# Dependency names by token segment, and output projection by token tile beside the FFN norms, in a two-layer hybrid decoder step

## The chip, the cores and the metric

One Trainium2 chip, eight cores. Every core runs the same program on its own slice of the tokens; there is no exchange between the cores. The metric is the device time of the slowest core in microseconds (us).

Engines are named as in the profile: PE (TensorE), ACT (ScalarE), DVE (VectorE), POOL (GpSimd) and SP (SyncE). PE multiplies, ACT and DVE read the results out of the eight accumulator banks, SP issues input and output transfers, and POOL issues all weight loads.

## The reference

A step over 8192 prompt tokens and 256 sample tokens through two layers. Layer 0 mixes tokens by a gated short convolution, layer 1 by sliding-window attention; both add a cross-attention into 256 memory tokens. Cut to what matters here:

```python
for i in range(DEPTH):                                   # 2 layers, D_MODEL 2048, D_FF 5632
    mkv = rmsnorm(mem_prompt, norm_mem[i]) @ w_mem_kv[i] # memory keys and values
    hp, hs = rmsnorm(xp, norm_mix[i]), rmsnorm(xs, norm_mix[i])
    # op, os_ = concat([token mixer(h), cross_attention(qm, mk, mv)]) @ w_out
    xp, xs = xp + op, xs + os_
    xp = xp + swiglu(rmsnorm(xp, norm_ffn[i]), w_gate[i], w_up[i], w_down[i])
    xs = xs + swiglu(rmsnorm(xs, norm_ffn[i]), w_gate[i], w_up[i], w_down[i])
y_prompt, y_sample = rmsnorm(xp, norm_final), rmsnorm(xs, norm_final)
```

The inputs and weights are float32. Weights are cast to bfloat16 on their way into the on-chip memory.

## The kernel before

**Layout.** A core holds 1186 token columns: 2 and 128 columns of the tokens ahead of its own (halo), 1024 prompt columns and 32 sample columns. The residual `xT` (region `RX`, float32) and the mixer's output `mixT` (region `RA`, bfloat16) are stored as 16 chunks of 128 features by 1186 columns. Work runs in three token tiles: `T0` is 0 to 512, 512 to 1024, 1024 to 1186 (162 columns); `T1m`, in the projection and FFN of layer 1, is 130 to 642, 642 to 1154, 1154 to 1186 (32 columns). They are called tile 0, 1 and 2 below.

**What sets the order.** The program is written as a list of items, and every engine runs its instructions in the order in which the items record them. `Prog.op` finds the waits: each operation names the pieces of memory that it reads and writes, and it waits for the last operation that touched a piece of the same name in a conflicting way. `View.r` makes those names: a region is cut into blocks of `gran` bytes, 1024 in `RX` and 512 in `RA`, whatever is stored in it. A chunk row of `mixT` has 2372 bytes, so blocks run across the edges of tiles and of chunks.

**Region RA is used several times over.** In the first 230 us it holds, instead of `mixT`, two input buffers `xs[0]` and `xs[1]` (8192 bytes each, at byte 0 and at byte 8192), the memory tokens `memT` (from byte 16384, 16 rows of 1024 bytes) and two small output buffers `stg[0]` and `stg[1]` (1024 bytes each, from byte 32768). All of these begin at a multiple of 512. At the end it holds the final norm's output `yTf`.

**The start.** `load_T` takes 128 token rows: one SP transfer of 1 MB into `xs[0]` or `xs[1]` by turns, 16 PE transposes, four evictions. There are 14 of them: ten for the tokens (`xe`) and, for each layer, two for the memory tokens (`mem`). They are interleaved with `mem_kv` of both layers: a norm of `memT` and four weight blocks, which write `o_mkv` through `stg[0]` and `stg[1]`. In PE's order: mem, mem, xe, norm, xe, block, block, xe, block, xe, block, xe; then mem, mem, xe, norm, xe, block, block, xe, block, xe, block, xe. A last small load, `sconv`, again goes through `xs[0]`.

**Norms.** `norm_tile` makes 16 squares on ACT into two small buffers `xsq` by turns, sums them by 16 PE matmuls with a matrix of ones (`onesb`), takes the root on ACT and the reciprocal on DVE into one buffer `rr`, and scales the 16 chunks on DVE by 16 scalar_tensor_tensor operations.

**Output projection and FFN.** `out_proj` goes over eight weight blocks of 2048 by 256 (1024 KB each in bfloat16); each block is used for all three tiles, 16 matmuls for each of two output chunks and each tile, and DVE adds the result to `xT`. Then `ffn` runs the three norms, and after them 11 groups of four gate/up blocks and two down blocks.

**Weights.** Four slots (`NS = 4`). The load of an item's block is recorded three items ahead, right behind the item that used the slot last; POOL waits there until PE is done with that item. Items without a block (norms) don't move the loads on.

Of the kernel before, what the change touches and what calls it, by code (L numbers as in the profile page):

```python
# [136 lines left out]


class Reg:

    def __init__(self, P, name, nbytes, gran=512):
        self.name = name
        self.gran = gran
        self.nbytes = nbytes
        self.t = P.sb(name, [128, nbytes // 2], BF16)


class View:
# [46 lines left out]
def build():  # L195
# [117 lines left out]
    def item(comp, ld=None):  # L313
        items.append((ld, comp))
# [752 lines left out]
```

How the kernel before makes its waits and increments, by code:

```python
        def run(eng_name, eh):  # L87
            waited = {}
            for o in ops:
                if o["eng"] != eng_name:
                    continue
                need = {}
                for j in o["deps"]:
                    p = ops[j]
                    key = ("d", p["dma"]) if p["dma"] is not None else ("e", p["eng"])
                    if p["sv"] > need.get(key, 0):
                        need[key] = p["sv"]
                for key, v in need.items():
                    if waited.get(key, 0) >= v:
                        continue
                    waited[key] = v
                    sem = dsem[key[1]] if key[0] == "d" else esem[key[1]]
                    eh.wait_ge(sem, v)
                if o["fn"] is None:
                    continue
                ins = o["fn"](eh)
                if o["dma"] is not None:
                    if not isinstance(ins, (list, tuple)):
                        ins = [ins]
                    assert len(ins) == o["ndma"], (len(ins), o["ndma"])
                    for x in ins:
                        x.then_inc(dsem[o["dma"]], 16)
                elif o["sig"]:
                    ins.then_inc(esem[eng_name], 1)
```

## Time and profile before

| | |
|---|---|
| time, median of 2 runs | 3906.22 us (3904.82 to 3907.61) |
| time of the profiled execution | 3912.08 us |
| its span, slowest core (core 2) | 3910.5 us; the other cores 3870.0 to 3906.7 us |
| PE busy | 3402.1 us, 87% of the span |
| PE weight loads (PEld) | 1775.2 us, 45% |
| DVE busy | 1468.5 us, 38% |
| ACT busy | 704.2 us, 18% |
| POOL busy | 453.5 us, 12% |
| bytes that the DMA engines moved | 293.63 MB, mean 75 GB/s |
| HBM read | 541.74 MB |

The page cuts the span into 40 slices of 98 us. PE's busy tenths are `5578885488899999699998898988889999999995`: PE is nearly full in the FFN of layer 0 (992 to 2090 us) and of layer 1 (2850 to 3790 us), and has gaps at the start (slices 1 to 3), in the convolution (slices 3 to 8), around the norms and in the last 120 us. Bytes moved count the bfloat16 side of a weight load; HBM reads count its float32 side, which is twice as large.

### The profile page before, as it was taken

The numbers are of one execution on the slowest core, as the hardware profiler recorded it, in microseconds if no ns is written. First come the engines' busy times: TensorE is split into PE (matmuls) and PEld (weight loads), VectorE is DVE, ScalarE is ACT, GpSimd is POOL, SyncE is SP. The second block draws the span as 40 slices with busy tenths as digits, with TensorE's granted clock in tenths as the row PEclk, the third lists the DMA queues.
The fourth block names the chain that finished last, engine by engine and source line by source line (L and its number), as shares of the span: only waits on it lengthen the run. The fifth ranks groups of instructions, "written<-read, shape, count | busy, mean of one in ns | idle before, by whom it ended". The sixth has DMA issues, their size and how long they took to land.

```text
span 3910.5 us, 60972 instructions; the slowest of 8 cores (3870.0 to 3910.5 us)
## 1 busy us (share of the span) xinstructions
PE 3402.1 (87%) x20902; PEld 1775.2 (45%) x21228; DVE 1468.5 (38%) x3563; ACT 704.2 (18%) x2085; POOL 453.5 (12%) x538
## 2 busy tenths in 40 slices
PE   5578885488899999699998898988889999999995
PEld 3433334444455555355554355554344444444442
DVE  2222322233333333133334367874333333333334
ACT  1110212122100000000001356663200000000003
POOL 0012222201011111111100010000101111111100
PEclk7779897788999999899998898757899999999996
DMA  9779999945356666456664762703646766676632
GB/s 151 130 74 124 101 120 113 130 69 54 44 65 65 66 67 68 49 65 65 66 71 63 93 87 37 93 2 41 63 49 72 75 76 69 72 76 69 74 44 89
DMA packets 716034, 293.63 MB, mean 75 GB/s; under 512 B 523844, under 2 KB 690180, under 8 KB 712982
## 3 DMA queue, kind: packets, MB, share of 16 engines
q0 software_dynamic: 708896, 263.22, 62.8%
q1 hardware_dynamic: 6840, 26.50, 2.1%
q8 instruction: 180, 2.95, 0.3%
q14 instruction: 118, 0.97, 0.1%
HBM read 541.74 MB, written 12.12 MB: 142 GB/s over the span
## 4 chain that ended last, share of the span: by engine, by line
PE 77%; DMA 11%; DVE 5%; issue 3%; ACT 3%; POOL 1%; ACTq 0%; SPq 0%; DVEq 0%; another core or an unknown queue 0%; POOLq 0%
PE bank L317 75%; DMA sb_slot<-conv_w_in 7%; PE bank L320 2%; ACT sb_rb L323 2%; DVE sb_ra L332 2%; DMA sb_ra<-xe 2%; DMA sb_rb<-cmk 1%; DVE sb_rb L420 1%; ACT sb_ptr L323 1%; DVE sb_rb L332 1%; DMA sb_ra<-mem 1%; DVE sb_st L475 0%; DVE sb_ra L347 0%; DMA sb_rc<-cwk 0%; POOL sb_slot L341 0%
## 5 line engine op out<-in xcount | busy, mean ns | idle before, releaser
L317 PE MATMUL bank<-sb_ra,sb_slot 128*128 128x512 bf16 (+2 forms) x9796 | 1597.0, 320 | 29.9 <-DVE sb_ra L332 19.2
L317 PE MATMUL bank<-sb_rb,sb_slot 128*128 128x512 bf16 (+4 forms) x7001 | 1233.2, 331 | 139.3 <-DMA sb_slot<-conv_w_in 109.6
L317 PEld LDWEIGHTS bank<-sb_ra,sb_slot 128*128 128x128 bf16 x9984 | 804.3, 97 | 820.8 <-issue 31.8
L317 PEld LDWEIGHTS bank<-sb_rb,sb_slot 128*128 128x128 bf16 x7136 | 617.0, 100 | 711.0 <-issue 184.1
L326 DVE TENSOR_TENSOR sb_rx<-sb_rx,bank 128x512 f32<-128x512 f32 (+2 forms) x1152 | 616.6, 544 | 352.9 <-PE bank L317 311.6
L326 DVE TENSOR_TENSOR sb_rb<-sb_rc,bank 128x512 bf16<-128x512 f32 (+2 forms) x264 | 143.7, 544 | 1206.0 <-PE bank L317 1206.0
L323 ACT ACTIVATE sb_rc<-bank 128x512 f32<-128x512 f32 (+7 forms) x363 | 169.4, 468 | 2200.1 <-PE bank L317 2061.0
L341 POOL DMA_DIRECT2D sb_slot<-w_gate x88 | 100.8, 1146 | 1179.3 <-PE bank L317 1179.3
L320 PE MATMUL bank<-sb_ident,sb_ra 128*128 128x128 f32 (+3 forms) x380 | 78.5, 375 | 112.9 <-DMA sb_ra<-xe 69.6
L317 PE MATMUL bank<-sb_rb,sb_onesb 128*128 128x512 bf16 (+4 forms) x269 | 108.1, 416 | 76.6 <-ACT sb_rb L323 71.0
L323 ACT ACTIVATE sb_rb<-sb_rx 128x512 bf16<-128x512 f32 (+3 forms) x240 | 115.3, 513 | 328.2 <-PE bank L317 287.6
L323 ACT ACTIVATE sb_er<-bank,sb_st 128x257 bf16<-128x257 f32 (+3 forms) x388 | 172.0, 443 | 3.6 <-DVE sb_st L484 1.7
L323 ACT ACTIVATE sb_ptr<-bank 128x256 bf16<-128x256 bf16 (+2 forms) x484 | 138.7, 286 | 179.9 <-DVE sb_st L484 59.6
L475 DVE TENSOR_REDUCE sb_st<-bank 128x1 f32<-128x257 f32 (+3 forms) x388 | 152.7, 394 | 5.8 <-PE bank L317 1.2
L317 PE MATMUL bank<-sb_ptr,sb_rc 128*128 128x128 bf16 (+1 forms) x712 | 107.5, 225 | 37.0 <-ACT sb_ptr L323 33.0
L341 POOL DMA_DIRECT2D sb_slot<-conv_w_in x96 | 109.8, 1146 | 221.3 <-PE bank L317 178.8
L329 DVE TENSOR_SCALAR sb_pr<-sb_er,sb_st 128x256 bf16<-128x256 bf16 (+2 forms) x388 | 117.4, 303 | 42.7 <-DVE sb_st L484 1.4
L320 PEld LDWEIGHTS bank<-sb_ident,sb_ra 128*128 128x128 f32 (+3 forms) x380 | 64.7, 198 | 125.8 <-issue 124.5
L320 PE MATMUL bank<-sb_identb,sb_pr 128*128 128x128 bf16 (+2 forms) x776 | 113.4, 219 | 3.7 <-DVE sb_pr L329 1.2
L341 POOL DMA_DIRECT2D sb_slot<-w_down x44 | 32.9, 748 | 710.2 <-PE bank L317 710.2
L317 PE MATMUL bank<-sb_rc,sb_ra 64*128 64x256 bf16 (+2 forms) x356 | 105.4, 297 | 6.2 <-ACT sb_er L323 3.1
L317 PE MATMUL bank<-sb_slot,sb_rb 128*128 128x256 bf16 (+1 forms) x544 | 88.9, 307 | 22.6 <-DVE sb_rb L332 22.5
(74 smaller groups left out, 1425.7 us busy)
## 6 DMA issues: line engine op xcount, KB each, us to landing
sb_slot<-w_gate POOLq DMA_DIRECT2D x88, 512.0 KB, 9.2
sb_slot<-w_up POOLq DMA_DIRECT2D x88, 512.0 KB, 11.2
sb_slot<-w_down POOLq DMA_DIRECT2D x44, 1024.0 KB, 8.7
sb_slot<-conv_w_in POOLq DMA_DIRECT2D x72, 512.0 KB, 18.9
sb_slot<-attn_w_in POOLq DMA_DIRECT2D x30, 1024.0 KB, 9.8
sb_slot<-conv_w_in POOLq DMA_DIRECT2D x24, 1024.0 KB, 23.9
sb_ra<-xe SPq DMA_DIRECT2D x9, 1024.0 KB
sb_slot<-w_mem_kv POOLq DMA_DIRECT2D x8, 1024.0 KB, 22.3
```

Source lines behind the costliest of these rows:

```text
L317: P.op("pe", lambda e: e.matmul(out, lhsT=lhsT, rhs=rhs, start=start, stop=stop), r=r, w=w)
L320: P.op("pe", lambda e: e.transpose(out=out, in_=in_, identity=idn), r=r, w=w)
L323: P.op("act", lambda e: e.activation(out=out, in_=in_, func=func, **kw), r=r, w=w)
L326: P.op(eng, lambda e: e.tensor_tensor(out=out, in0=in0, in1=in1, op=op), r=r, w=w)
L329: P.op(eng, lambda e: e.tensor_scalar(out=out, in0=in0, scalar1=s1, scalar2=None, op0=op0), r=r, w=w)
L332: P.op("dve", lambda e: e.scalar_tensor_tensor(out=out, in0=in0, scalar=scalar, in1=in1, op0=op0, op1=op1), r=r, w=w)
L341: P.op(eng, lambda e: [e.dma_start(out=o, in_=i) for o, i in pairs], r=r, w=w, dma=key, ndma=len(pairs))
L420: P.op("dve", lambda e: e.reciprocal(out=rr.ap[:, :n], in_=rr.ap[:, :n]), r=rr.r(), w=rr.r())
L475: P.op("dve", lambda e: e.tensor_reduce(out=stt[:nq, 1:2], in_=sin, axis=AX.X, op=ALU.max, negate=True), r=sres_in, w=sres)
```

## The change

Three edits, in two parts.

**Names.** `RX` and `RA` are no longer cut into equal blocks. A name is now a chunk (4 x 1186 bytes in `RX`, 2 x 1186 in `RA`) and one of 16 column segments of it, whose bounds `BND` are the bounds of the tiles and of the 128-column attention blocks. Two operations on different tiles, or on different chunks, of `xT` or `mixT` no longer share a name. The views `xs`, `memT`, `stg` and `yTf` in `RA` get their names from the same segments.

**Order.** `out_proj` and the norm loop at the head of `ffn` are replaced by `out_proj_and_norm`: projection of tile 0 with all eight blocks, then of tile 1 with all eight, then norm 0, projection of tile 2 with all eight, norm 1, norm 2. Each weight block is loaded three times in each layer, 24 loads instead of 8.

```diff
+BND = [0, 2, 130, 258, 386, 512, 514, 642, 770, 898, 1024, 1026, 1154, 1162, 1170, 1178, 1186]
...
+    def names(self, lo, hi):
+        if not self.colbytes:
+            g = self.gran
+            return ["%s%d" % (self.name, i) for i in range(lo // g, (hi - 1) // g + 1)]
+        cs = self.colbytes * TOK
+        out = []
+        for c in range(lo // cs, (hi - 1) // cs + 1):
+            ca = (max(lo, c * cs) - c * cs) // self.colbytes
+            cb = (min(hi, (c + 1) * cs) - c * cs + self.colbytes - 1) // self.colbytes
+            for k in range(len(BND) - 1):
+                if BND[k] < cb and BND[k + 1] > ca:
+                    out.append("%s%d_%d" % (self.name, c, k))
+        return out
...
-                for i in range(lo // g, (hi - 1) // g + 1):
-                    names.add("%s%d" % (self.reg.name, i))
+                names.update(self.reg.names(lo, hi))
...
-    RX = Reg(P, "rx", 16 * TOK * 4, gran=1024)
+    RX = Reg(P, "rx", 16 * TOK * 4, colbytes=4)
-    RA = Reg(P, "ra", 16 * TOK * 2)
+    RA = Reg(P, "ra", 16 * TOK * 2, colbytes=2)
...
+    def out_proj_and_norm(W, l, TL):
+        out_proj_tile(W, *TL[0])
+        out_proj_tile(W, *TL[1])
+        ffn_norm(l, *TL[0])
+        out_proj_tile(W, *TL[2])
+        ffn_norm(l, *TL[1])
+        ffn_norm(l, *TL[2])
...
-        for (a, b) in TL:
-            norm_tile(lambda c, a=a, b=b: xT.ap[:, c, a:b], lambda c, a=a, b=b: xT.r(c, (a, b)), b - a, 2 + l,
-                      lambda c, a=a, b=b: mixT.ap[:, c, a:b], lambda c, a=a, b=b: mixT.r(c, (a, b)))
...
-        out_proj(cwout)
+        out_proj_and_norm(cwout, 0, T0)
...
-        out_proj(awout, T1m)
+        out_proj_and_norm(awout, 1, T1m)
```

`out_proj_tile(W, a, b)` is `out_proj` for one tile, and `ffn_norm(l, a, b)` is one pass of the norm loop.

**PE, output projection of layer 0.** `sb_ra` is `mixT`, `sb_slot` a weight slot, `sb_rb` with `sb_onesb` a norm's sums, and the last size is the tile's column count. Before, from the last output chunk to the first FFN block:

```order
L317 MATMUL bank<-sb_ra,sb_slot 128x512 x32
L317 MATMUL bank<-sb_ra,sb_slot 128x162 x16
L317 MATMUL bank<-sb_rb,sb_onesb 128x512 x32
L317 MATMUL bank<-sb_rb,sb_onesb 128x162 x16
L317 MATMUL bank<-sb_ra,sb_slot 128x512 x64
L317 MATMUL bank<-sb_ra,sb_slot 128x162 x32
```

Of the change, the whole projection and the first FFN block:

```order
L337 MATMUL bank<-sb_ident,sb_oconvT 10x128 x12
L334 MATMUL bank<-sb_ra,sb_slot 128x512 x512
L334 MATMUL bank<-sb_rb,sb_onesb 128x512 x16
L334 MATMUL bank<-sb_ra,sb_slot 128x162 x256
L334 MATMUL bank<-sb_rb,sb_onesb 128x512 x16
L334 MATMUL bank<-sb_rb,sb_onesb 128x162 x16
L334 MATMUL bank<-sb_ra,sb_slot 128x512 x64
L334 MATMUL bank<-sb_ra,sb_slot 128x162 x32
```

The 256 matmuls of tile 2 now stand together, behind norm 0's sums, and the sums of norms 1 and 2 stand between them and the FFN.

**SP, the first input loads.** `mem` and `xe` go to `xs[0]` and `xs[1]` by turns; `s_pe`, `s_act`, `s_dve` are counts of the engines, `d_` counts of transfers. Before:

```order
L341 DMA sb_ra<-mem 128x2048 x2
L341 DMA sb_ra<-xe 128x2048 [waits s_pe,d_9]
L341 DMA sb_ra<-xe 128x2048 [waits d_10,s_pe]
L341 DMA o_mkv<-sb_ra 128x256 [waits s_dve] x4
L341 DMA sb_ra<-xe 128x2048 [waits s_pe,d_9]
```

Of the change:

```order
L358 DMA sb_ra<-mem 128x2048
L358 DMA sb_ra<-mem 128x2048 [waits s_pe,d_9,s_act]
L358 DMA sb_ra<-xe 128x2048 [waits s_pe,d_10]
L358 DMA sb_ra<-xe 128x2048 [waits s_pe,d_9,s_act,s_dve]
L358 DMA o_mkv<-sb_ra 128x256 [waits s_dve] x4
L358 DMA sb_ra<-xe 128x2048 [waits d_10,s_pe]
```

The second load now waits for PE, and the fourth for ACT and DVE as well; each of them also waits for the transfer just ahead of it (`d_9` and `d_10` are the counts of `xs[0]` and `xs[1]`) where it waited for the one before that.

**DVE, the copies into the output buffers.** The two copies of a `mem_kv` block, into `stg[0]` and `stg[1]`; `d_11` and `d_12` count the transfers out of them. One pair of before and one of the change, with the eviction of a token load behind it:

```order
L347 COPY sb_ra<-bank 128x256 [waits d_11,s_pe,s_dve]
L347 COPY sb_ra<-bank 128x256 [waits s_dve,d_12,s_pe]
L347 COPY sb_rx<-bank 128x4x128 [waits s_pe,s_dve]
L347 COPY sb_rx<-bank 128x4x128 [waits s_dve,s_pe]
L347 COPY sb_ra<-bank 128x4x128 [waits s_pe] x4
```

```order
L364 COPY sb_ra<-bank 128x256 [waits s_dve,d_12,s_pe]
L364 COPY sb_ra<-bank 128x256 [waits s_dve,d_11,s_pe]
L364 COPY sb_rx<-bank 128x4x128 [waits s_pe] x2
L364 COPY sb_ra<-bank 128x4x128 [waits s_pe] x2
L364 COPY sb_ra<-bank 128x4x128 [waits s_dve,s_act,s_pe]
```

The copy into one buffer now waits for the transfer out of the other.

## Rows read from the trace of the kernel before

**Rows 1.** Timeline, PE, start: start us, us, instruction, count [idle before <-releaser].

```profile
29.64 3.65 PE L320 MATMUL bank<-sb_ident,sb_ra 128*128 128x128 f32 x16 [7.64 <-DMA sb_ra<-xe]
...
44.50 9.62 PE L317 MATMUL bank<-sb_rb,sb_slot 128*128 128x256 bf16 x32
...
109.30 3.59 PE L320 MATMUL bank<-sb_ident,sb_ra 128*128 128x128 f32 x16 [7.64 <-DMA sb_ra<-xe]
...
139.83 9.50 PE L317 MATMUL bank<-sb_rb,sb_slot 128*128 128x256 bf16 x32
```

**Rows 2.** Timeline, SP's queue, the same stretch.

```profile
19.60 2.80 SPq L341 DMA_DIRECT2D sb_ra<-xe  x2
...
102.74 0.34 SPq L341 DMA_DIRECT2D sb_ra<-xe  x1
103.24 10.07 SPq L341 DMA_DIRECT2D sb_ra<-mem  x2
```

**Rows 3.** Chain that ended last, in order of time: start us, us, what.

```profile
3.44 12.24 DMA sb_ra<-mem
```

**Rows 4.** Timeline, DVE, start: memory norm's reciprocal and scaling, one block's two copies.

```profile
41.83 1.75 DVE L420 RECIPROCAL sb_rb<-sb_rb 128x256 f32<-128x256 f32 x1 [7.75 <-ACT sb_rb L323]
43.77 6.42 DVE L332 SCALAR_TENSOR_TENSOR sb_rb<-sb_ra,sb_gvec,sb_rb 128x256 bf16<-128x256 f32 x16 [0.18 <-DVE sb_rb L420]
...
83.20 0.42 DVE L347 COPY sb_ra<-bank 128x256 f32<-128x256 f32 x1 [1.79 <-PE bank L317]
85.08 0.42 DVE L347 COPY sb_ra<-bank 128x256 f32<-128x256 f32 x1 [1.46 <-PE bank L317]
```

**Rows 5.** DMA issues: what, engine, count, KB each, median us to landing.

```profile
sb_slot<-attn_w_out POOLq DMA_DIRECT2D x8, 1024.0 KB, 10.5
...
o_mkv<-sb_ra SPq DMA_DIRECT2D x16, 128.0 KB, 1.9
```

**Rows 6.** Timeline, PE, projection, norms and FFN start of layer 0.

```profile
818.52 21.77 PE L317 MATMUL bank<-sb_ra,sb_slot 128*128 128x512 bf16 x118 [0.22 <-issue]
...
947.11 0.59 PE L317 MATMUL bank<-sb_rb,sb_onesb 128*128 128x512 bf16 x2
...
960.75 1.01 PE L317 MATMUL bank<-sb_rb,sb_onesb 128*128 128x512 bf16 x2 [2.74 <-ACT sb_rb L323]
...
975.63 0.52 PE L317 MATMUL bank<-sb_rb,sb_onesb 128*128 128x162 bf16 x2 [3.43 <-ACT sb_rb L323]
...
991.88 20.34 PE L317 MATMUL bank<-sb_ra,sb_slot 128*128 128x512 bf16 x102 [9.44 <-DVE sb_ra L332]
```

**Rows 7.** The same of layer 1.

```profile
2686.57 33.81 PE L317 MATMUL bank<-sb_ra,sb_slot 128*128 128x512 bf16 x201 [0.31 <-DVE sb_ra L347]
...
2804.95 0.59 PE L317 MATMUL bank<-sb_rb,sb_onesb 128*128 128x512 bf16 x2
...
2848.46 21.85 PE L317 MATMUL bank<-sb_ra,sb_slot 128*128 128x512 bf16 x115 [9.37 <-DVE sb_ra L332]
```

**Rows 8.** Timeline, DVE, norm 1 of layer 0.

```profile
975.36 3.35 DVE L420 RECIPROCAL sb_rb<-sb_rb 128x512 f32<-128x512 f32 x1 [1.14 <-ACT sb_rb L323]
978.82 10.69 DVE L332 SCALAR_TENSOR_TENSOR sb_ra<-sb_rx,sb_gvec,sb_rb 128x512 bf16<-128x512 f32 x16
```

**Rows 9.** Timeline, POOL, first tile of layer 1's input projection.

```profile
2152.94 1.14 POOL L341 DMA_DIRECT2D sb_slot<-attn_w_in  x1 [5.95 <-PE bank L317]
...
2187.24 1.14 POOL L341 DMA_DIRECT2D sb_slot<-attn_w_in  x1 [5.51 <-PE bank L317]
```

**Rows 10.** Stretches: us, busy us of PE, PEld, DVE, ACT, POOL, PEclk, DMA share, GB/s.

```profile
640.00:760.00 120.00, 52.76 (x484) 49.64 (x482) 25.49 (x89) 16.11 (x53) 33.07 (x76) 0.72 1.28 124
...
946.00:992.00 46.00, 21.84 (x66) 6.14 (x65) 30.93 (x40) 24.93 (x50) 2.29 (x2) 0.57 0.25 24
...
2150.00:2160.00 10.00, 9.95 (x47) 4.51 (x47) 0.69 (x1) 1.20 (x2) 1.47 (x2) 1.00 1.14 141
...
2180.00:2190.00 10.00, 9.95 (x47) 4.53 (x47) 0.69 (x1) 1.07 (x2) 2.29 (x2) 1.00 1.24 145
```

More of the change, by code:

```diff
@@ L136, in emit, with __init__ @@
         self.es.close()
+BND = [0, 2, 130, 258, 386, 512, 514, 642, 770, 898, 1024, 1026, 1154, 1162, 1170, 1178, 1186]
 class Reg:
-    def __init__(self, P, name, nbytes, gran=512):
+    def __init__(self, P, name, nbytes, gran=512, colbytes=0):
         self.name = name
@@ L144, in __init__ @@
         self.nbytes = nbytes
+        self.colbytes = colbytes
         self.t = P.sb(name, [128, nbytes // 2], BF16)
+    def names(self, lo, hi):
[11 more added lines that the diff above has]
+        return out
 class View:
@@ L652, in cache_prep, with out_proj_tile, comp, ffn_norm @@
             DMA("sp", [(owvs_d[s, 0:120, :], cwv[s, 8:128, :])], [], ["owvs%d" % s], "owvs%d" % s)
+    def out_proj_tile(W, a, b):
+        for db in range(8):
+            def comp(s, db=db):
+                Ws = s_in[s]
+                for dd in range(2):
+                    d = 2 * db + dd
+                    bt, br = bank()
+                    mm16(bt[:, :b - a], br, lambda kc: Ws.ap[:, kc, dd * 128:(dd + 1) * 128], lambda kc: mixT.ap[:, kc, a:b],
+                         lambda kc: Ws.r() + mixT.r(kc, (a, b)))
+                    TT("dve", xT.ap[:, d, a:b], xT.ap[:, d, a:b], bt[:, :b - a], ALU.add, xT.r(d, (a, b)) + [br], xT.r(d, (a, b)))
+            item(comp, win(W, db * 256))
+    def ffn_norm(l, a, b):
+        norm_tile(lambda c, a=a, b=b: xT.ap[:, c, a:b], lambda c, a=a, b=b: xT.r(c, (a, b)), b - a, 2 + l,
+                  lambda c, a=a, b=b: mixT.ap[:, c, a:b], lambda c, a=a, b=b: mixT.r(c, (a, b)))
+    def out_proj_and_norm(W, l, TL):
[5 more added lines that the diff above has]
+        ffn_norm(l, *TL[2])
     def ffn(l, TT_=None, mid=None):
         TL = TT_ or T0
-        for (a, b) in TL:
-            norm_tile(lambda c, a=a, b=b: xT.ap[:, c, a:b], lambda c, a=a, b=b: xT.r(c, (a, b)), b - a, 2 + l,
-                      lambda c, a=a, b=b: mixT.ap[:, c, a:b], lambda c, a=a, b=b: mixT.r(c, (a, b)))
         sgn = [0]
```

## The prediction

> **What bounds the kernel now.** The spans of the cores come first: all eight are within 1% of each other, so one core's trace stands for all; it is that of core 2, the slowest. The page's busy shares and slices then say that PE is the bound, 87% of the span, with holes in a few stages. So I read stretch by stretch, and only those that the change touches.
>
> At the start, the timelines of PE and SP side by side show PE waiting for token loads: 7.64 us ahead of one load's transposes, and again ahead of another's [rows 1]. The two loads issued together from 19.60 show what two buffers are for: the second comes in while PE is still at the work of the first [rows 2].
>
> At the output projections, PE runs without a gap from 818.52 to 947.11 (128.6 us) in layer 0 and from 2686.57 to 2804.95 (118.4 us) in layer 1. Then it has the norms' hole: the FFN begins at 991.88 and at 2848.46, so 44.8 and 43.5 us pass in the norms [rows 6, 7]. In 946 to 992 PE's granted clock is 0.57 of full and the DMA engines are at a quarter [rows 10]. These two holes, 88 us, are all that the new order can win. From the projection's start to the FFN's start a layer now takes 173.4 and 161.9 us.
>
> The new order uses a 1024 KB block for one tile only. There is a stage that already does so: the first tile of layer 1's input projection, 32 matmuls of 512 columns for each block. There POOL issues six loads from 2152.94 to 2187.24, one in 6.86 us, each after a wait for PE [rows 9]. PE is busy 9.95 of 10 us, and the DMA engines move 141 to 145 GB/s at a share of 1.14 to 1.24 [rows 10]. So PE needs 6.86 us for an item, and a load (1.05 MB) takes 7.2 to 7.4 us where they follow each other; I take 7.4. The lag of 0.5 us an item is covered there by the loads issued ahead.
>
> **The start: names (a loss).** The new names in `RA` are 16 segments of chunks of 2372 bytes, but `xs`, `memT` and `stg` lie at multiples of 512 and 1024 bytes. Byte 8192, where `xs[1]` begins, is column 538 of chunk 3, inside the segment 514 to 642: both buffers own its name. Byte 16384 is column 1076 of chunk 6, inside 1026 to 1154: `xs[1]` and the first row of `memT` share it. The two `stg` buffers share one as well. The built order shows the waits. So a token load can start only when the one just before it has been transposed, and the load into `xs[1]` behind the first memory norm only when that norm's first chunk is scaled.
>
> Price. A load takes 6.6 us from issue to landing (102.74 to 109.30) up to 10.0 (19.60 to 29.64) [rows 1, 2]; loads that follow one another alone should be near the lower end, I take 7.5. Transposes take 3.65 [rows 1].
>
> First group (mem, mem, xe, norm, xe, block). The first mem load came after 12.24 us beside the second [rows 3]; alone I take 10, so landed at 13.4 and transposed at 17.1. The second: 17.1 + 7.5 + 3.65 = 28.2. The first xe: 39.4. The norm: from the end of an xe's transposes to the reciprocal now 8.5 us (33.29 to 41.83), to the first chunk scaled 2.3 more [rows 1, 4], so 50.2. The next xe: 50.2 + 7.5 + 3.65 = 61.4. The block's first half, now stretched to 9.62 us by the scaling beside it, ran to 54.1 [rows 1]; it would now run at 3.7 us and end at 65.1. Loss 11 us.
>
> Second group. Before, from the xe load that landed at 109.30 (transposed 112.9) to the same half block's end at 149.3 [rows 1]. Now: mem 124.1, mem 135.2, xe 146.4, then 8.5 to the reciprocal, 1.75 for it, 6.42 for the scaling [rows 4], 163.1 at the earliest, the next xe coming in beside it. Loss 14 us.
>
> The `stg` copies: the second copy of a block waits for the transfer out of the first, 0.42 + 1.9 us and its issue, 2.5 to 2.7, where it now comes 1.88 us after [rows 4, 5]; 0.8 us, and SP issues the next xe behind it, six times: 5 us. `sconv`, the last small load, is issued behind the last transposes instead of beside them: about the 1.9 us of a small transfer and its issue [rows 5], 3 us.
>
> Sum 33 us. With 6.6 us a load and 3 less for the rest it is 24; with 10 us a load it is 33 + 6 x 2.5 = 48. Nothing hides it: the convolution behind it starts with all four slots full in either case, and then waits for weights, so it begins and ends later by as much.
>
> Elsewhere the finer names take away DVE's waits for its own additions (972 of them in the built order). DVE is 38% busy and PE doesn't run into it in the FFN, whose slices stand at 9 tenths; I cost it at nothing, a few us of gain at most. At the end `yTf` chunks share names with their neighbours: a transpose waits for one more scaling, 0.67 us (10.69 / 16 [rows 8]), two passes; left out.
>
> **The new order, layer 0.** Time runs from the projection's first matmul, with four blocks in the slots. Tiles 0 and 1: 16 items of 6.86 us, 109.8 us. Norm 0's squares wait for PE to use the two `xsq` buffers, and PE, in order, comes there only now: its sums take what they take today, 947.11 to 958.0 (960.75 less 2.74 idle) [rows 6], 10.9 us. So the overlap does not hide the sums, it hides root, reciprocal and scaling. Now 120.7.
>
> Tile 2: its matmuls are the rest of today's projection, 128.6 - 109.8 = 18.8 us, 2.35 an item. But its eight blocks are loads 17 to 24. Load 5 is issued when item 1 is done, at 6.9, and lands 10.5 later [rows 5], at 17.4; each further one 7.4 later: load 16 at 98.8 (needed at 102.9), load 20 at 128.4, load 24 at 158.0. Tile 2 ends at 160.4 instead of 139.5, at either clock.
>
> Norms 1 and 2: sums 11.4 us (960.75 to 972.2) and 6.8 (975.63 to 982.4) [rows 6], between them a root, 0 to 2.7 us, I take 1.5: 180.1. There the FFN starts on tile 0. Norm 1's reciprocal and scaling (3.35 and 10.69 [rows 8]) end about 15 us after its sums, just when PE comes to tile 1 (1.5 + 6.8 + 6.9). The FFN's first blocks queue behind load 24 and are here by then. 180.1 against 173.4: 6.7 us slower.
>
> **Layer 1.** Tile 2 has 32 columns: 118.4 - 109.8 = 8.6 us of matmuls [rows 7], 1.1 an item, so it ends at 159.1. Norm 2's sums are at most 5.5 us (today's three norms to 2839.1 take 34.2 us, layer 0's 35.3). 159.1 + 11.4 + 1.5 + 5.5 = 177.5 against 161.9: 15.6 us slower.
>
> **One rule weighed.** The interval of loads carries both terms, and the trace gives 7.2 to 7.4 us where loads follow each other [rows 10]. The Trainium skill, "DMA: Bandwidth & Descriptors", section "Bandwidth", gives a core about 358 GB/s from HBM when its pair streams too; a block is read as 2.1 MB of float32, so an estimate from that page is 5.9 us. By it load 24 would come at 151.2 (load 21, issued at 123.1, plus 10.5 and three more), 6.8 earlier in each layer, and the time 14 us less. The row is slower than the page, and the row decides.
>
> **Sum.** 33 + 6.7 + 15.6 = 55 us. On the profiled execution's 3912.1 us that is 3967; it stands 6 us above the median of the runs, 3906, so I forecast 3961 us, 1.4% slower.
>
> **The rivals.** *Loads slower with all cores in the projection.* It is a place where every load is pressed, and all eight cores come there within some tens of us. For it: in 640 to 760 the DMA engines gave 124 GB/s at a share of 1.28 [rows 10], 8.5 us for a block. Against: in that stage two blocks of three are loaded as two halves with rows half as long (`win2`), which the projection's are not. At 8.5 us load 24 lands 20.9 us later, twice, so 97 us in all, 4003, slower by 2.5%. It passes 2% (78 us) from an interval of 8.0 us. Chance 0.17.
>
> *The start's loss does not arrive,* because the delayed stretch is taken up by the convolution's own wait for weights. For it: PE waits there. Against: slots can't be filled further ahead. 3906 + 22 = 3928. Chance 0.10.
>
> *The overlap does what it says:* tile 2's blocks are there in time. Then each layer ends at 120.7 plus its matmuls and sums: 159.2 and 147.7, 14 us less each; with the start 3911. It needs load 24 some 20 us earlier than any row lets it come. Chance 0.07. With the start free as well, 3878, still within 2%; to be faster by 2% the holes of 88 us would have to go almost whole. Chance 0.03.
>
> *The forecast's own case,* 3938 to 3984, has 0.63. A time above 3984 is slower by over 2%, below 3828 faster; 2% is about what a measurement of this kernel can tell from no change. Faster 0.03, same 0.80, slower 0.17. The range for 8 in 10 is 3922 to 4000: it leaves out the full overlap below and the loads at conv-like speed above.
>
> **What would show it.** Right: PE's transposes at the start each stand behind a load issued after the transposes before; the first FFN matmul comes later after the projection's start in both layers; PE waits for `conv_w_out` and `attn_w_out` in tile 2 and nowhere in tiles 0 and 1; the sums of norm 0 are still a gap of some 11 us. Wrong: POOL's issues in tile 0 further apart than 6.9 us, PE waiting for blocks before tile 2, or the convolution's first matmuls no later than now.

## The result and the profile after

The change makes the kernel slower: 4028.75 us against 3906.22 us, a ratio of 1.0314 with a 95% interval of 1.0283 to 1.0345. The forecast had the sign right and less than half of the size: 3961 us, with a range that ended at 4000. Ratios here and below are over undisturbed executions, each against the kernel before on the same chip.

The profiled execution has a span of 4014.8 us on its slowest core, 104.3 us more than before. Lines of code are shifted by 17 (L317 is now L334, L320 L337, L332 L349, L347 L364). Three stretches make up these 104.3 us: the start 56.8 us, layer 0 from the projection's start to the FFN's start 20.4 us, layer 1 the same 27.0 us.

**The start.** PE's timeline (start us, us, instruction, count, idle before and who ended it):

```profile
16.43 3.65 PE L337 MATMUL bank<-sb_ident,sb_ra 128*128 128x128 f32 x16 [16.43 <-DMA sb_ra<-mem]
30.54 3.51 PE L337 MATMUL bank<-sb_ident,sb_ra 128*128 128x128 f32 x16 [10.46 <-DMA sb_ra<-mem]
44.31 3.45 PE L337 MATMUL bank<-sb_ident,sb_ra 128*128 128x128 f32 x16 [10.26 <-DMA sb_ra<-xe]
...
68.00 3.66 PE L334 MATMUL bank<-sb_rb,sb_slot 128*128 128x256 bf16 x32
...
157.96 3.65 PE L337 MATMUL bank<-sb_ident,sb_ra 128*128 128x128 f32 x16 [5.07 <-DMA sb_ra<-mem]
166.82 3.64 PE L337 MATMUL bank<-sb_ident,sb_ra 128*128 128x128 f32 x16 [5.21 <-DMA sb_ra<-xe]
...
181.57 9.54 PE L334 MATMUL bank<-sb_rb,sb_slot 128*128 128x256 bf16 x32 [0.20 <-DVE sb_rb L349]
...
270.78 0.59 PE L334 MATMUL bank<-sb_rb,sb_onesb 128*128 128x512 bf16 x1 [1.47 <-ACT sb_rb L340]
```

The first three loads now come one by one, the second and the third each some 10 us behind the transposes of the one ahead. In the second group it is 5 us (5.07 and 5.21). What differs is what else the DMA engines carry (no run tests it apart): from 20.0 to 30.5, the time of the second load, they move as much for POOL's first weight blocks (q0) as for the load itself (q1), while from 153 to 158 they move the load alone. A row of this view has the queue, its packets, MB and share of the 16 engines; the first two are of 20.0 to 30.5, the third of 153 to 158:

```profile
q0 software_dynamic: 2055, 1.04, 83.2%
q1 hardware_dynamic: 144, 1.05, 33.2%
...
q1 hardware_dynamic: 144, 1.05, 57.3%
```

The first half block ends at 71.7 where it ended at 54.1, the second group's at 191.1 where it ended at 149.3 [rows 1], and the convolution norm's first sums come at 270.78 where they came at 213.99. So the delay is 17.5, then 41.8, then 56.8 us. And there is a wait that the kernel before doesn't have, in the view of the transfers out to `o_mkv` (who waited: us, times; then the time from issue to landing), and below it two of DVE's copies in the first blocks (a row's bracket is its wait):

```profile
  DVE sb_ra L364: 40.3, 8
...
DMA to landing us min/median/max: 1.8/4.4/9.5
```

```profile
82.43 0.42 DVE L364 COPY sb_ra<-bank 128x256 f32<-128x256 f32 x1 [5.95 <-DMA o_mkv<-sb_ra]
88.33 0.42 DVE L364 COPY sb_ra<-bank 128x256 f32<-128x256 f32 x1 [5.47 <-DMA o_mkv<-sb_ra]
```

The eight copies that wait for a store wait 5 us each on average, not the fraction of a microsecond of the forecast.

**The projections.** PE's timeline of layer 0, whose projection begins at 876.24, and of tile 2 in layer 1, whose projection begins at 2759.14 (the last row of each, the FFN's start, is cut by the end of the view):

```profile
992.70 0.59 PE L334 MATMUL bank<-sb_rb,sb_onesb 128*128 128x512 bf16 x2
...
1003.60 10.57 PE L334 MATMUL bank<-sb_ra,sb_slot 128*128 128x162 bf16 x128
1020.51 3.90 PE L334 MATMUL bank<-sb_ra,sb_slot 128*128 128x162 bf16 x32 [6.35 <-DVE sb_rx L343]
...
1036.01 4.48 PE L334 MATMUL bank<-sb_ra,sb_slot 128*128 128x162 bf16 x32 [3.35 <-DMA sb_slot<-conv_w_out]
1046.59 4.48 PE L334 MATMUL bank<-sb_ra,sb_slot 128*128 128x162 bf16 x32 [6.10 <-DMA sb_slot<-conv_w_out]
...
1070.04 5.33 PE L334 MATMUL bank<-sb_ra,sb_slot 128*128 128x512 bf16 x13
```

```profile
2902.53 1.01 PE L334 MATMUL bank<-sb_ra,sb_slot 128*128 128x32 bf16 x32 [5.73 <-DMA sb_slot<-attn_w_out]
...
2917.63 1.02 PE L334 MATMUL bank<-sb_ra,sb_slot 128*128 128x32 bf16 x32 [7.61 <-DMA sb_slot<-attn_w_out]
2928.88 1.01 PE L334 MATMUL bank<-sb_ra,sb_slot 128*128 128x32 bf16 x32 [10.23 <-DMA sb_slot<-attn_w_out]
...
2948.01 2.29 PE L334 MATMUL bank<-sb_ra,sb_slot 128*128 128x512 bf16 x5 [0.22 <-issue]
```

Norm 0's sums are still a gap, 992.70 to 1003.60. PE waits for a block twice in tile 1 of layer 0 as well (2.14 and 1.70 us), where the forecast had no wait. Then tile 2 waits for its blocks, as foreseen, but two things are later than forecast. Its fifth block, load 21, is taken up 144.3 us after the projection's start (1020.51) and 143.4 in layer 1 (2902.53), where the forecast's chain has it at 135.8. (The row at 1020.51 names DVE; by the trace's landing times load 21 landed at 1020.27, so both ended that wait.) And the eighth block comes 10.6 us after the seventh in layer 0 and 11.3 us in layer 1, where the forecast had 7.4. POOL's timeline of layer 0 shows what was issued when:

```profile
1008.00 1.14 POOL L358 DMA_DIRECT2D sb_slot<-conv_w_out  x1 [13.20 <-PE bank L334]
...
1014.97 1.14 POOL L358 DMA_DIRECT2D sb_slot<-conv_w_out  x1 [1.30 <-PE bank L334]
1024.97 1.14 POOL L358 DMA_DIRECT2D sb_slot<-w_gate  x1 [8.86 <-PE bank L334]
1026.10 1.15 POOL L358 DMA_DIRECT2D sb_slot<-w_up  x1
1033.27 1.14 POOL L358 DMA_DIRECT2D sb_slot<-w_gate  x1 [6.02 <-PE bank L334]
```

Load 21 is the row at 1008.00, 131.8 us after the projection's start. It goes into the slot of load 17, the first block of tile 2, so POOL waits for PE to be done with that block, and PE comes to it only behind norm 0's sums. Meanwhile the DMA engines run dry: 29 GB/s (the last number of the row) from 1005 to 1011. In layer 1 they don't, with 142 GB/s from 2876 to 2882; there the loads up to 20 had already fallen behind (load 20 taken up at 136.7, forecast 128.4).

```profile
1005.00:1011.00 6.00, 6.00 (x78) 6.00 (x76) 5.02 (x4) 1.80 (x4) 1.91 (x2) 0.87 0.27 29
```

Load 24 is the row at 1014.97; the FFN's first halves go out behind it. By the sizes of the trace's packets (512 bytes for the projection's blocks, 256 for `w_gate` and `w_up`) the engines began with the FFN's blocks before load 24 was done: between 1040.0 and 1046.2 they carried 2349 packets of 256 bytes and the last 401 of 512.

Three of PE's waits over the whole span, by what they were for (total us, times, longest):

```profile
PE bank L337 <- DMA sb_ra<-xe: 113.8, 9, 19.4
...
PE bank L334 <- DMA sb_slot<-attn_w_out: 38.8, 8, 10.2
...
PE bank L334 <- DMA sb_slot<-conv_w_out: 17.1, 5, 6.1
```

The wait for `xe` was 69.6 us before; the kernel before has none for `attn_w_out` and `conv_w_out`.

### The profile page after: what moved, and what is told of

Its sections match the earlier page's. It is cut to its first block, busy times and chain, and to the rows that moved or that the text cites. A ratio compares the mean times of both kernels' runs of the same rounds, so it can differ in the third digit from the quotient of the medians.

```text
span 4014.8 us, 60286 instructions; the slowest of 8 cores (3984.0 to 4014.8 us)
## 1 busy us (share of the span) xinstructions
PE 3418.7 (85%) x20912; PEld 1793.1 (45%) x21228; DVE 1445.8 (36%) x3563; ACT 703.0 (18%) x2085; POOL 489.1 (12%) x570
## 4 chain that ended last, share of the span: by engine, by line
PE 74%; DMA 15%; DVE 4%; issue 3%; ACT 3%; POOL 1%; ACTq 0%; SPq 0%; DVEq 0%; another core or an unknown queue 0%; POOLq 0%
PE bank L334 72%; DMA sb_slot<-conv_w_in 6%; PE bank L337 2%; DMA sb_ra<-xe 2%; ACT sb_rb L340 2%; DMA sb_slot<-attn_w_out 2%; DMA sb_slot<-conv_w_out 1%; DMA sb_rb<-cmk 1%; DMA o_mkv<-sb_ra 1%; DVE sb_rb L437 1%; DMA sb_ra<-mem 1%; DVE sb_ra L349 1%; ACT sb_ptr L340 1%; DVE sb_rb L349 1%; DVE sb_st L492 1%
## 5 line engine op out<-in xcount | busy, mean ns | idle before, releaser
L334 PE MATMUL bank<-sb_ra,sb_slot 128*128 128x512 bf16 (+2 forms) x9808 | 1611.7, 322 | 72.7 <-DMA sb_slot<-attn_w_out 38.8
L334 PE MATMUL bank<-sb_rb,sb_slot 128*128 128x512 bf16 (+4 forms) x7001 | 1236.7, 332 | 130.6 <-DMA sb_slot<-conv_w_in 97.5
L334 PEld LDWEIGHTS bank<-sb_ra,sb_slot 128*128 128x128 bf16 x9984 | 815.2, 98 | 866.8 <-issue 81.0
L334 PEld LDWEIGHTS bank<-sb_rb,sb_slot 128*128 128x128 bf16 x7136 | 622.5, 100 | 700.4 <-issue 177.4
L343 DVE TENSOR_TENSOR sb_rx<-sb_rx,bank 128x512 f32<-128x512 f32 (+2 forms) x1152 | 593.3, 542 | 381.3 <-PE bank L334 380.8
L337 PE MATMUL bank<-sb_ident,sb_ra 128*128 128x128 f32 (+3 forms) x380 | 82.1, 387 | 179.2 <-DMA sb_ra<-xe 113.8
L334 PE MATMUL bank<-sb_rb,sb_onesb 128*128 128x512 bf16 (+4 forms) x267 | 105.8, 411 | 69.0 <-ACT sb_rb L340 64.3
L337 PEld LDWEIGHTS bank<-sb_ident,sb_ra 128*128 128x128 f32 (+3 forms) x380 | 67.9, 205 | 193.2 <-issue 192.1
L334 PE MATMUL bank<-sb_ptr,sb_rc 128*128 128x128 bf16 (+1 forms) x712 | 107.5, 225 | 37.0 <-ACT sb_ptr L340 32.8
L337 PE MATMUL bank<-sb_identb,sb_pr 128*128 128x128 bf16 (+2 forms) x776 | 113.1, 219 | 3.9 <-DVE sb_pr L346 1.4
L437 DVE RECIPROCAL sb_rb<-sb_rb 128x512 f32<-128x512 f32 (+4 forms) x17 | 41.2, 2425 | 196.0 <-ACT sb_rb L340 196.0
L334 PE MATMUL bank<-sb_rc,sb_ra 64*128 64x256 bf16 (+2 forms) x356 | 105.4, 297 | 6.0 <-ACT sb_er L340 3.2
```

Of the source, the lines that this page charges most:

```text
L334: P.op("pe", lambda e: e.matmul(out, lhsT=lhsT, rhs=rhs, start=start, stop=stop), r=r, w=w)
L337: P.op("pe", lambda e: e.transpose(out=out, in_=in_, identity=idn), r=r, w=w)
L343: P.op(eng, lambda e: e.tensor_tensor(out=out, in0=in0, in1=in1, op=op), r=r, w=w)
L437: P.op("dve", lambda e: e.reciprocal(out=rr.ap[:, :n], in_=rr.ap[:, :n]), r=rr.r(), w=rr.r())
```

## The experiments

One table serves all. Each profiled run has the records of all eight cores, and the columns are medians over the eight, in us: the convolution norm's first sums from the span's start (start), and the FFN's first matmul counted from the projection's first matmul (layers). In the kernel before that FFN matmul stands alone and PE then waits 9.4 us for DVE's scaling [rows 6, 7], so its 164.9 and 151.9 are too good by some 10 us. The ratio is to the kernel before, by time.

| kernel | start | layer 0 | layer 1 | ratio, 95% interval |
|---|---|---|---|---|
| before | 210.3 | 164.9 | 151.9 | 1 |
| the change | 268.0 | 191.4 | 187.6 | 1.0314 (1.0283 to 1.0345) |
| e5, the change again | 262.4 | 187.4 | 182.3 | 1.0277 (1.0244 to 1.0309) |
| e1, names only | 265.3 | 164.2 | 152.4 | 1.0153 (1.0131 to 1.0175) |
| e2, order only | 205.6 | 203.3 | 192.6 | 1.0223 (1.0202 to 1.0244) |
| e3, buffers apart | 206.2 | 190.2 | 184.6 | 1.0152 (1.0129 to 1.0175) |
| e6, only `stg` apart | 241.3 | 186.3 | 179.9 | 1.0214 (1.0191 to 1.0238) |
| e10, names only, apart | 201.5 | 164.1 | 151.9 | 0.9979 (0.9937 to 1.0021) |
| e4, FFN load held | 264.0 | 181.1 | 180.0 | 1.0226 (1.0208 to 1.0245) |
| e8, held and apart | 201.9 | 180.7 | 178.9 | 1.0089 (1.0054 to 1.0123) |
| e11, two passes, apart | 204.9 | 162.2 | 150.2 | 0.9967 (0.9921 to 1.0013) |
| e9, sums within | 204.5 | 148.0 | 134.4 | 0.9881 (0.9822 to 0.9940) |

The first two rows are the profiles of the section above. e1 to e4 ran on one chip, e5 to e8 on a second, e9 to e11 on a third. e7 is the kernel of e11 (207.2, 161.3 and 148.7 us); the ratio of e11 stands for both. e5 shows what a chip is worth: the same program has each stretch 4 to 6 us shorter there, and 0.4% less loss.

### The two parts apart

e1 is the change without the new order:

```diff
         TL = TT_ or T0
+        for (a, b) in TL:
+            ffn_norm(l, a, b)
...
-        out_proj_and_norm(cwout, 0, T0)
+        out_proj(cwout)
...
-        out_proj_and_norm(awout, 1, T1m)
+        out_proj(awout, T1m)
```

> The new names with the projection and the norms of before. Theory A (the two parts add up, as the two traces read): the start is late by 57 us (conv norm's first sums at about 271 us instead of 214), the layers take their 173 and 162 us, so 3963 us, 1.4% slower than before. Rival B (the start's delay is taken up in the convolution's own wait for weights): within 10 us of before. Rival C (the finer names also give something back in the FFN, where DVE's waits for its own additions are gone): 3940 or less although the start is late by 57.

e2 is the change without the new names:

```diff
-    RX = Reg(P, "rx", 16 * TOK * 4, colbytes=4)
+    RX = Reg(P, "rx", 16 * TOK * 4, gran=1024)
-    RA = Reg(P, "ra", 16 * TOK * 2, colbytes=2)
+    RA = Reg(P, "ra", 16 * TOK * 2)
```

> The new order with the names of before. Theory A (the two parts add up): start as before, layers 194 and 189 us, so 3953 us, 1.2% slower than before. Rival D (the old names tie tile 2 to norm 0: the 512-byte blocks run across the edges of tiles, so tile 2's matmuls wait for norm 0's scaling, their slots come free late and the last blocks land later): about 10 us more in each layer, 3973 us, 1.7% slower; PE would then wait for DVE's scaling right behind norm 0's sums.

The names alone cost 1.5%, and all of it is the start: 265.3 against 210.3, while the layers are those of before. The order alone costs 2.2% with a start like that of before. So two separate losses, and B falls: nothing takes up the late start. C, 3940 us or less, is not reached: e1 loses about 59 us (51 to 68) by time, where C has 34 at most. A smaller gain stays open; e10 comes back to it.

D holds, and is dearer than expected. PE's timeline of e2 behind norm 0's sums in layer 0:

```profile
909.44 0.59 PE L334 MATMUL bank<-sb_rb,sb_onesb 128*128 128x512 bf16 x2
...
927.16 0.29 PE L334 MATMUL bank<-sb_ra,sb_slot 128*128 128x162 bf16 x1 [7.20 <-DVE sb_ra L349]
927.72 0.30 PE L334 MATMUL bank<-sb_ra,sb_slot 128*128 128x162 bf16 x1 [0.26 <-DVE sb_ra L349]
...
936.33 9.87 PE L334 MATMUL bank<-sb_ra,sb_slot 128*128 128x162 bf16 x114 [0.37 <-DVE sb_ra L349]
```

Tile 2 and norm 0 share no data, but share names: 7.20 us for the first scaled chunk, and then one matmul per scaling. Its slots come free later, and so do the blocks behind. Against e3, which has the same order and start with the new names, e2 is longer by 13 and 8 us in the two layers and by 10 us behind each of the two FFN starts (there the first 32 matmuls take 18.7 and 18.6 us, in e3 9.2 and 8.9): some 40 us in these stages, 0.7% (28 us) by time, that the finer names save in this order. That is why the change loses 3.1% and not the 3.8% that e1 and e2 add up to.

### The start

e3 moves the four buffers of region `RA` so that none shares a segment with another:

```diff
-    xs = [View(RA, 8192 * i, (D,), F32) for i in range(2)]
-    memT = View(RA, 16384, (16, 256), F32)
-    stg = [View(RA, 32768 + 1024 * i, (256,), F32) for i in range(2)]
+    xs = [View(RA, 4 * 2 * TOK * i, (D,), F32) for i in range(2)]
+    memT = View(RA, 8 * 2 * TOK, (16, 256), F32)
+    stg = [View(RA, 15 * 2 * TOK + 1028 * i, (256,), F32) for i in range(2)]
```

(`mstg`, used once ahead of them, goes to chunk 15 as well.)

> The change with xs[1], memT and the two stg buffers moved to places where no two of them own a segment together (xs[1] at the start of chunk 4, memT at that of chunk 8, stg in chunk 15 on either side of column 514). Theory A: the start's 57 us come back whole, 3972 us, 1.7% slower than before, and the loads go out in pairs again. Rival E (part of the start's loss is not from shared names, but from 1 MB loads that are slower in the new program): less than 40 us come back, 3990 us or more.

e6 moves `stg` (and `mstg`) alone, e5 is its yardstick:

```diff
-    stg = [View(RA, 32768 + 1024 * i, (256,), F32) for i in range(2)]
+    stg = [View(RA, 15 * 2 * TOK + 1028 * i, (256,), F32) for i in range(2)]
```

> The change with only the two stg buffers moved apart; xs and memT go on sharing. Theory S (the eight waits of DVE for a store, 40.3 us in the trace of the change, cost 25 us of the start's 57): the conv norm's first sums come at 242 us, 0.65% better than the change. Rival T (the forecast's price, 5 us, and the rest is the loads): 262 us, 0.1% better. Rival U (the slow stores only fill time in which PE waits for xe loads anyway): no change at all.

> The change itself, unaltered, on the chip of the other three: their yardstick. 3.1% slower than before, as first measured; by stages (medians of the eight cores) start 267 us, layers 191 and 188.

e3 has the start of before, 206.2, some 58 us less than e1 and e4 on the same chip, and E falls: within what a chip is worth, the whole loss was shared names. The start's first rows in PE's timeline of e3 are those of before again, two loads transposed in one go:

```profile
16.02 5.94 PE L337 MATMUL bank<-sb_ident,sb_ra 128*128 128x128 f32 x32 [16.02 <-DMA sb_ra<-mem]
29.57 3.65 PE L337 MATMUL bank<-sb_ident,sb_ra 128*128 128x128 f32 x16 [7.60 <-DMA sb_ra<-xe]
```

e6 takes 21 us off the start and 0.63% (24 us) off the time: S, not T or U. In e6 no copy waits for a store any more, though the stores are no quicker than before: 1.8 to 9.7 us. A warning could have been read in the kernel before. The row in [rows 5] is a median over 16 stores, whose mean is 3.8 us, and the view of these transfers has the spread beside it (minimum, median, maximum):

```profile
DMA to landing us min/median/max: 1.7/1.9/12.5
```

e10 has the names with the buffers apart and the old order (e1 with the moves of e3):

> The new names with the old order, and the buffers moved apart. If the names' 57 us at the start come only from shared segments, the start is that of before, and what is left is what the finer names give: by the eight cores' medians 12 us in layer 0 and 7 us in layer 1 (the FFN begins as soon as its own tile is scaled, where before it stalled some 10 us), so 0.5% faster than before. The forecast's own price for it, nothing: 0 to 0.1%.

Its ratio, 0.9979 with an interval to either side of 1, doesn't tell 0 from 0.5%. Its trace does show the gain: PE goes from norm 2's sums straight on, where it waited 9.4 us before [rows 6, 7]; the FFN's first 32 matmuls take 8.9 and 9.3 us by the medians, 18.3 and 19.1 before. Some 4 us go the other way at the end of the span, as told below.

```profile
953.00 0.57 PE L334 MATMUL bank<-sb_rb,sb_onesb 128*128 128x162 bf16 x2 [0.30 <-ACT sb_rb L340]
953.51 46.78 PE L334 MATMUL bank<-sb_ra,sb_slot 128*128 128x512 bf16 x248
```

### The order

e4 is the change with one more dependence: the first FFN block's load also reads the name of the slot of load 24, and so waits until that has landed.

```diff
-    def win2(Wa, ca, Wb, cb):
+    def win2(Wa, ca, Wb, cb, behind=False):
...
-            DMA("pool", [(s_in[s].ap[:, :, 0:128], sa), (s_in[s].ap[:, :, 128:256], sb_)], [], s_in[s].r(), "slot%d" % s)
+            DMA("pool", [(s_in[s].ap[:, :, 0:128], sa), (s_in[s].ap[:, :, 128:256], sb_)],
+                s_in[(s - 1) % NS].r() if behind else [], s_in[s].r(), "slot%d" % s)
...
+                item(comp, win2(wg[l], f * 128, wu[l], f * 128, behind=f == 0))
```

> The change with the first FFN block's load held until the projection's 24th load has landed. Theory F (load 24 takes 13 and 16 us because the FFN's loads share the engines with it): load 24 takes 7.5 us, lands at about 163 after the projection's start in either layer, the layers are 6 and 8 us shorter, 4015 us against 4029. Rival G (the 24th load is slow for another reason): it lands at 169 as before and the time is that of the change. Rival H (the FFN's first blocks, now issued later, come too late): load 24 is early, but PE waits for w_gate behind norm 2, and the time is that of the change or longer.

e8 is e4 with the buffers of e3:

> The change with the buffers apart and the first FFN load held behind load 24. If the start (57 us) and the sharing at the last block (18 us by the eight cores' medians) are separate and add up: start 206 us, layers 181 and 180, 1.1% slower than before. If the hold's 35 us of gain was the layers and not the chip: 0.65%.

F holds. PE's timeline of e4, the end of tile 2 in layer 0 and in layer 1:

```profile
1013.51 4.05 PE L334 MATMUL bank<-sb_ra,sb_slot 128*128 128x162 bf16 x32 [2.99 <-DMA sb_slot<-conv_w_out]
1018.64 2.40 PE L334 MATMUL bank<-sb_ra,sb_slot 128*128 128x162 bf16 x32 [1.08 <-DMA sb_slot<-conv_w_out]
...
2884.35 1.01 PE L334 MATMUL bank<-sb_ra,sb_slot 128*128 128x32 bf16 x32 [5.64 <-DMA sb_slot<-attn_w_out]
2890.45 1.01 PE L334 MATMUL bank<-sb_ra,sb_slot 128*128 128x32 bf16 x32 [5.09 <-DMA sb_slot<-attn_w_out]
```

The last block comes 5.1 and 6.1 us after the seventh, where in the change it took 10.6 and 11.3, and G falls. Norm 1's sums, behind tile 2, then begin 161.2 and 160.8 us after the projection's start; the forecast had 160.4 and 159.1. Against e3 on the same chip the layers are 9.1 and 4.6 us shorter, 13.7 in all, where 14 were expected; against e5, e8's are 6.7 and 3.4 shorter. H falls: the FFN starts where norm 2's sums end, so its blocks were there. e4's time improves by more than its layers (1.0226 for 1.0314), but the change itself came out at 1.0277 on another chip, so I don't read more into it. All eight cores hold their loads back in e4, so it isn't shown whether the last block was slowed by its own core's loads or by those of the other cores. e8 shows that the two losses add up: 1.0277 to 1.0089, 73 us, of them some 60 at the start and 10 in the layers by the medians. Its own ratio can't tell the two expectations apart: the interval, 0.5 to 1.2%, holds both 1.1 and 0.65%.

e7 and e11 are one kernel: e3 with 16 loads a layer in place of 24.

```diff
-        out_proj_tile(W, *TL[0])
-        out_proj_tile(W, *TL[1])
+        out_proj_tile(W, TL[0], TL[2])
         ffn_norm(l, *TL[0])
-        out_proj_tile(W, *TL[2])
+        ffn_norm(l, *TL[2])
+        out_proj_tile(W, TL[1])
         ffn_norm(l, *TL[1])
-        ffn_norm(l, *TL[2])
```

(`out_proj_tile` now takes one tile or several for each block.)

> The change with all buffers apart and 16 loads a layer for 24: the blocks go once over tiles 0 and 2, then norms 0 and 2, once more over tile 1, then norm 1. Theory V (the order's loss is that tile 2's eight blocks can't come faster than one in 7.5 us, and no PE time is long enough to cover them): no wait for a block in the second pass over 2 us, the FFN starts about 160 and 149 us after the projection's start (change 191 and 188; before 164 and 152 with a stall of some 10 us behind it), about 7 us stall at tile 1 of the first block, in all within 0.3% of before. Rival W (moving the norms between passes costs by itself, through clock or DVE): the layers stay over 170 us.

> The kernel with 16 loads a layer once more, for a time over several runs: layers 161 and 149 as in its first profile, within 0.3% of before (the first series gave 3876 us against 3877).

V holds. PE's timeline of e11 in layer 0:

```profile
790.27 74.87 PE L334 MATMUL bank<-sb_ra,sb_slot 128*128 128x512 bf16 x512
864.98 0.59 PE L334 MATMUL bank<-sb_rb,sb_onesb 128*128 128x512 bf16 x2
...
885.38 57.15 PE L334 MATMUL bank<-sb_ra,sb_slot 128*128 128x512 bf16 x256
942.38 0.59 PE L334 MATMUL bank<-sb_rb,sb_onesb 128*128 128x512 bf16 x2
```

The 256 matmuls of the second pass run without a wait, and the layers are 28 and 34 us shorter than e3's; W falls. The stall of some 7 us that V has behind the FFN's start did not come: its first 32 matmuls take 8.8 and 7.5 us, no more than e3's. So what the order costs is the third pass, whose matmuls are too short to cover its loads. But nothing is won against before either (0.9967, interval across 1): norms 0 and 2 sit in the middle, with PE waiting for ACT in their sums (864.98 to 885.38), and norm 1 at the end.

### A version that beats both

e9 has e3's names and buffers and loads each block once, as before. The sums are what is moved: a chunk is squared as soon as its addition is done, its ones matmul is recorded a group or two of matmuls later, and three banks are kept for the three sums. The last two blocks go tile 2, tile 0, tile 1, so that norms 2 and 0 get root, reciprocal and scaling beside the matmuls of tile 1; the first FFN block goes over tiles 0, 2, 1. `drain(k)` records the ones matmuls of all but the last k chunks, and behind a sum's sixteenth the root and the reciprocal; `some(5)` records five of the scalings that wait then.

```diff
+        def group(s, d, ti, k=2):
...
+            TT("dve", xT.ap[:, d, a:b], xT.ap[:, d, a:b], bt[:, :n], ALU.add, xT.r(d, (a, b)) + [br], xT.r(d, (a, b)))
...
+            ACTF(q.ap[:, :n], xT.ap[:, d, a:b], AF.Square, xT.r(d, (a, b)), q.r())
+            pend.append((ti, q))
+            drain(k)
...
+                    for sl, d in ((p, 12), (p, 13), (s, 14), (s, 15)):
+                        group(sl, d, 1, 1)
+                        if d < 15:
+                            some(5)
```

> A version meant to beat both: names by segment with the buffers apart, every block loaded once as before, but each finished chunk is squared and summed at once, its ones matmul two groups of matmuls later; the last two blocks go tile 2, tile 0, tile 1, and norms 2 and 0 are rooted and scaled beside them; the first FFN block goes over tiles 0, 2, 1. Theory (the hole of before is the sums' wait for ACT and the tail of root, reciprocal and scaling, and all but norm 1's tail can lie beside the projection's matmuls): FFN starts at about 139 us after the projection's start in layer 0 (128.6 of matmuls, 8 of sums, 2 of wait) and at 128 in layer 1, then 5 to 10 us of stall at tile 1; with the finer names' gain 1.4% faster than before, 3824 us against 3877. Rival (DVE, which has the additions and the scaling at once, gives the banks back late and PE waits for it): layers 150 and 140 or more, at most 0.8% faster.

1.2% faster than before (0.6 to 1.8), 3848 us, and some 4% under the change. The layers, 148.0 and 134.4, lie between theory and rival. The theory's stall of 5 to 10 us behind the FFN's start did not come. PE's timeline at the end of the projection in layer 0, and below it the row of the whole stretch (us, then PE's busy us), show where the 9 us over the theory sit there:

```profile
940.81 3.61 PE L334 MATMUL bank<-sb_ra,sb_slot 128*128 128x512 bf16 x16
949.36 0.38 PE L334 MATMUL bank<-sb_rb,sb_onesb 128*128 128x512 bf16 x1 [4.94 <-ACT sb_rb L340]
...
957.18 0.38 PE L334 MATMUL bank<-sb_rb,sb_onesb 128*128 128x512 bf16 x1 [2.09 <-ACT sb_rb L340]
```

```profile
809.50:957.40 147.90, 140.48 (x816) 72.51 (x817) 46.68 (x82) 30.33 (x57) 13.14 (x12) 0.98 0.47 58
```

The two waits are 7.0 us, where the theory had 2; the other 4 are PE's busy time, 140.5 us where the theory had 136.6. The wait of 4.94 us is the rival in small: ACT's square waits for an addition that stands on DVE behind norm 0's reciprocal and five scalings (DVE begins the reciprocal at 941.03 and the addition at 947.81). Layer 1's 6 us are not shown.

## Why the prediction was half right

**What bounds the kernel.** Held: in this order the loads of tile 2 cost more than is won in the two holes.

**The start, 33 us forecast, 56.8 measured.** That the names tie the buffers together, and that nothing hides the delay, was right (e1, e3). The terms:

- Group 1, 11 us forecast, 17.5 measured. The step that failed is "alone I take 10" and 7.5 for a load. It left out the weight blocks that POOL loads at the same time (read from the views above). The first load's transposes begin at 16.43, not 13.4, no sooner than beside the second one (12.24 us from 3.44 [rows 3]); the next two loads take 10.46 and 10.26 us. In group 2, where no weights come in, a single load takes some 5 us, less than 7.5.
- The copies into `stg`, 5 us forecast, 21 to 24 measured (e6). The step that failed is "0.42 + 1.9 us and its issue": 1.9 is the median of stores whose times run from 1.7 to 12.5 us, and in the change the eight copies wait 5 us each on average.
- Group 2 and `sconv`, 14 and 3 us forecast. Group 2 lost 11.5 (from the transposes of the `xe` ahead of it to the half block's end 47.9 us, 36.4 before), by its quicker loads, and `sconv` 2.6: about right. With group 1's 17.5 that leaves 25.2 of the 56.8 in the stretches of the copies, near what e6 gave back.

**The layers, 6.7 and 15.6 us forecast, 20.4 and 27.0 measured.** What held: norm 0's sums as a gap of 10.9 us, tile 2 as the place of the long waits, norms 1 and 2 between it and the FFN, no stall of the FFN behind them. One sign of being wrong showed in small, PE waiting for blocks before tile 2 (2.14 and 1.70 us in layer 0). Load 24 was taken up 170.4 and 169.7 us after the projection's start, not landed at 158.0 (medians of the eight cores 168.0 and 168.5). Two steps failed.

- "Each further one 7.4 later", with load 20 at 128.4 and load 24 at 158.0. By load 21 the chain was already 6 us late in both layers (medians 141.9 and 142.1, forecast 135.8), before any packet of its core's FFN blocks had moved. In layer 0 that is the issue of load 21 behind norm 0's sums: norm 0 came at 116.5 us after the projection's start and not at 109.8, and the loads ahead did not hide that lag. In layer 1 it is loads that came later and further apart up to load 20. No run takes this step apart, so its cause is read from the trace and not tested.
- "The FFN's first blocks queue behind load 24." They don't wait for it to be done; their packets move beside its last ones. Holding them back is worth 9.1 and 4.6 us (e4 against e3).

A small term: the last block's 32 matmuls in layer 0 took 4.48 us, at a granted clock of 0.52, where the forecast had 2.35 "at either clock".

With the FFN's loads held back (e4, e8) the layers are 180.7 to 181.1 and 178.9 to 180.0, where the forecast had 180.1 and 177.5. That they come so near is in part luck: in e4 load 21 is late too (medians 140.1 and 141.8), and the three loads behind it take 19.7 and 19.1 us together, less than three times 7.4.

The Trainium skill, "DMA: Bandwidth & Descriptors", section "Queues, rings and completion order", says of SP's and ACT's queues that completion is not in the order of issue. This case's packets show for POOL's queue that later loads move before an earlier one is done (2349 packets of theirs beside its last 401); whether one of them was also complete first is not shown.

**The names elsewhere, nothing forecast.** The forecast let the FFN start right behind norm 2's sums, so its 180.1 and 177.5 already leave out the 9.4 us wait of before [rows 6, 7]. It didn't see that the order without the names would be some 30 us worse (e2 against e3). And at the end, where it left out the shared names of `yTf`, the time from the final norm's first sums to the span's end is 98.9 to 100.1 us in the kernels with the new names and 95.6 and 93.6 in those without (before, e2; medians of the cores). No run moved `yTf`, so that its names are the cause is not shown.

**The rule weighed.** The row was right as a mean. In 946 to 992, in the projection, the DMA engines move 141 GB/s (the row's last number), 7.4 us for a block of 1.05 MB, and not 5.9:

```profile
946.00:992.00 46.00, 41.95 (x184) 18.25 (x186) 7.94 (x12) 0.00 (x0) 6.85 (x6) 0.96 1.22 141
```

By the trace's landing times, loads 5 to 20 came 7.5 us apart on average in layer 0 and 7.7 in layer 1, but single ones 5.3 to 10.5. Loads 22 to 24 of layer 0 in e4's trace came 5.2 to 5.4 us apart. What sets the interval is open.

**The rivals.** Slower loads (8.5 us a block) fall by the same numbers: the time came near the 4003 us of this rival, and past it, for other reasons. A start that doesn't arrive falls by e1, the full overlap by every run with this order. The range failed because its bounds for the copies and for loads 21 and 24 were not bounds: for the copies a median stood in for a spread, and for the loads no late end was priced at all.

## What to carry to other kernels

When names of dependence are made finer, lay every other use of the same memory out anew, or it is tied together where it was free before. Price a wait that a change puts on the path by the spread of its times in the trace, not by the median. Price a load with what else the DMA engines carry in that stretch, ask which matmul frees its slot and where PE comes to that, and let no load "queue behind" another without asking whether they share engines. And to hide a norm, take its sums out of the norm's own loop and feed them where the chunks are made, rather than load weights again to move the loop.

## What the runs showed of the hardware that was not expected

- A load's last part is slowed by loads issued later: the last 1 MB block came 10.6 and 11.3 us after the one before it, 5.1 and 6.1 with the later ones held back on all cores. How the engines came to take later packets ahead of the rest of an earlier load is not settled here.
- A 1 MB load of SP took some 10 us to PE's transposes while as many bytes of weight blocks moved beside it, and some 5 us with nothing beside it.
- Stores of 128 KB took 1.7 to 12.5 us in the first 210 us of the kernel before, which has weight loads and input loads beside them.
- In tile 2 of layer 1, where PE is busy 8.1 of 46 us, the granted clock is 0.50, the 1.2 GHz level, in the whole stretch, after a stretch of waits; 32 matmuls of 162 columns in layer 0's tile 2 took 4.48 us where e4 shows 2.40 at its last block. PE was waiting for loads there, so only the last block's 2.1 us were on the path; the norms' sums behind it wait for ACT.

```profile
2884.00:2930.00 46.00, 8.11 (x257) 7.55 (x258) 16.14 (x32) 2.92 (x4) 11.40 (x10) 0.50 1.27 141
```
